# Decay rows of a state-space stage: loaded from scratch memory as broadcasts and masked by GpSimd, in place of TensorE products

## The edit

The cumulative sums, 64 rows (two directions, 32 heads) of 256 numbers, are written once to scratch memory in DRAM. For each group, ScalarE's queue issues four loads, one per head, that bring the two rows of a head to all 128 partitions. GpSimd adds the mask (-1e30) to them, and copies and masks the half that is needed twice. ScalarE then takes the exponential in place, in SBUF. The TensorE products that spread and masked the rows, and the selection columns for them, are gone. The rows' high and low parts are gone too. The buffer of the exponentials is now two buffers of two heads each instead of one. A small change in `gate_sum`'s consumer replaces a semaphore by another one.

```diff
-    ART = at("acs_rows", kb, [P, SEQ], F32R); kb += 2
+    ART = at("acs_rows", kb, [64, SEQ]); kb += 1
...
-    EX = at("ex", 172.5, [P, 2, 768])
+    EX = [at("ex_a", 160, [P, 2, 768]), at("ex_b", 172.5, [P, 2, 768])]
...
+        acs_dram = nc.dram_tensor("acs_scratch", (2, HEADS, SEQ), F32, kind="Internal").ap()
...
-            def ssd_rows(g, r):
-
-                if not (isinstance(g, int) and g == 0 and r == 0):
-                    pe.wait_ge(e_ok, g * 4 + r)
-                for d in range(2):
-                    one = SEL[:, d, r:r + 1].to_broadcast([P, P])
-                    if d == 0:
-                        spans = ((0, 0, 256, 0), (256, 128, 128, 256))
-                    else:
-                        spans = ((0, 0, 256, 128), (256, 0, 128, 256))
-                    for o0, q0, n, m0 in spans:
-                        nc.tensor.matmul(SB[d][:, o0:o0 + n], one, ART[:, q0:q0 + n], start=True, stop=True)
-                        o = nc.tensor.matmul(SB[d][:, m0:m0 + P], IDR[:], NEGR[:, d, :], start=False, stop=True,
-                                             skip_group_check=True)
-                o.then_inc(r_done, 1)
...
             def ssd_hooks(g):
-                return {0: lambda: ssd_cb(g), 1: lambda: (ssd_off(g, 1), ssd_rows(g, 0)), 2: lambda: ssd_rows(g, 1),
-                      3: lambda: (ssd_y(g, 0), ssd_rows(g, 2)), 4: lambda: (ssd_y(g, 1), ssd_rows(g, 3)),
-                      5: lambda: ssd_y(g, 2), 6: lambda: ssd_y(g, 3)}
+                return {0: lambda: ssd_cb(g), 1: lambda: ssd_off(g, 1), 3: lambda: ssd_y(g, 0), 4: lambda: ssd_y(g, 1),
+                        5: lambda: ssd_y(g, 2), 6: lambda: ssd_y(g, 3)}
...
-                for r0 in (0, 32, 64, 96):
-                    d = r0 // 32 % 2
-                    o = act.copy(ART[r0:r0 + 32, :], SB[3][r0:r0 + 32, d * 256:(d + 1) * 256])
+                for d in range(2):
+                    o = act.copy(ART[32 * d:32 * d + 32, :], SB[3][32 * d:32 * d + 32, d * 256:(d + 1) * 256])
                 o.then_inc(cums_ok, 1)
+                act.wait_ge(cums_ok, 5)
+                act.dma_start(acs_dram.rearrange("d h q -> (d h) q"), ART[:]).then_inc(stored, 16)
...
+            def rows_load(g, x):
+
+                if isinstance(g, int) and g == 0:
+                    act.wait_ge(stored, 16)
+                    act.wait_ge(sg_ok, 8)
+                else:
+                    act.wait_ge(m_ok, g * 4 + (2 * x - 2))
+                h0 = g * 4 + 2 * x
+                if not isinstance(g, int):
+                    h0 = act.snap(h0)
+                for r in range(2):
+                    act.dma_start(EX[x][:, r].rearrange("p (d q) -> p d q", d=2)[:, :, 0:SEQ],
+                                  acs_dram[:, bass.ds(h0 + r, 1), :].rearrange("d h q -> h d q")[0].partition_broadcast(P)
+                                  ).then_inc(rows_in[x], 16)
+
             def exps(g, r):
 
-                act.wait_ge(r_done, g * 4 + r + 1)
-                if not (isinstance(g, int) and g * 4 + r < 2):
-                    act.wait_ge(m_ok, g * 4 + r - 1)
-                e = EX[:, r % 2]
-                for d, k, o0, n, to in ((0, 0, 0, 256, 0), (0, 1, 256, P, 256), (1, 0, 256, P, 384), (1, 1, 0, 256, 512)):
-                    o = act.activation(e[:, to:to + n], SB[d][:, o0:o0 + n], ACT.Exp,
+                if r % 2 == 0:
+                    act.wait_ge(masked, g * 2 + (r // 2 + 1))
+                e = EX[r // 2][:, r % 2]
+                for d, k, o0, n in ((0, 0, 0, 256), (0, 1, 256, P), (1, 0, 640, P), (1, 1, 384, 256)):
+                    o = act.activation(e[:, o0:o0 + n], e[:, o0:o0 + n], ACT.Exp,
                                        bias=ACS[:, 1, k, bass.ds(g * 4 + (32 * d + r), 1)])
                 o.then_inc(e_ok, 1)
 
             def ssd_mid(g):
-                return {3: H(cb_out, g), 4: H(exps, g, 0), 5: H(exps, g, 1), 6: H(exps, g, 2), 7: H(exps, g, 3)}
+                mid = {3: H(cb_out, g), 4: H(exps, g, 0), 5: H(exps, g, 1), 6: H(exps, g, 2), 7: H(exps, g, 3)}
+                if not isinstance(g, int) or g < 7:
+                    mid[8], mid[10] = H(rows_load, g + 1, 0), H(rows_load, g + 1, 1)
+                return mid
...
+            def mask(g, x):
+
+                pool.wait_ge(rows_in[x], g * 32 + 32)
+                e = EX[x]
+                neg = CON[:, CAT["neg_f"]:CAT["neg_f"] + 2 * P].rearrange("p (d q) -> p d q", d=2)
+                for r in range(2):
+                    pool.tensor_tensor(e[:, r].rearrange("p (d q) -> p d q", d=2)[:, :, 256:],
+                                       e[:, r, P:P + 512].rearrange("p (d q) -> p d q", d=2)[:, :, 0:P], neg, ALU.add)
+                for d, o0 in ((0, 0), (1, 512)):
+                    o = pool.tensor_tensor(e[:, :, o0:o0 + P], e[:, :, o0:o0 + P],
+                                           neg[:, d].unsqueeze(1).to_broadcast([P, 2, P]), ALU.add)
+                o.then_inc(masked, 1)
+
             group(0, True)
+            mask(0, 0)
+            mask(0, 1)
             with pool.Fori(1, GROUPS) as g:
+                mask(g, 0)
                 group(g)
+                mask(g, 1)
```

More of the change, by code:

```diff
@@ L223, in two_blocks_kernel @@
     IDR = at("ident_r", kb, [P, P], F32R); kb += 0.5
-    NEGR = at("neg_r", kb, [P, 2, P], F32R); kb += 1
     MOD = at("mod", kb, [P, 6, KT]); kb += 0.375
@@ L254, in two_blocks_kernel @@
     AW = at("dt_tmp", 120, [P, 4, 4, 64])
-    A2 = at("dt_a_twice", 126, [P, NT, 2, 64])
+    A2 = at("dt_a", 126, [P, NT, 64])
     DTC = at("dt_cols", 124, [64, 2 * SEQ])
@@ L267, in two_blocks_kernel @@
     CBS = at("cb", 170, [P, NT, SEQ])
-    SEL = at("sel", 172, [P, 2, RH], F32R)
-    ID2 = at("ident_twice", 172.125, [P, 64])
-    EX = at("ex", 172.5, [P, 2, 768])
+    EX = [at("ex_a", 160, [P, 2, 768]), at("ex_b", 172.5, [P, 2, 768])]
     MM = at("m", 178.5, [P, 2, NT, SEQ])
@@ L336, in two_blocks_kernel @@
         sc_ok, xt_act, xt_dve = sem("sc_ok"), sem("xt_act"), sem("xt_dve")
-        gate_in, gate_used, gsum_done, gate_col = [sem(f"gate_in{x}") for x in range(3)], sem("gate_used"), sem("gsum_done"), sem("gate_col")
+        gate_in, gate_used, gsum_done = [sem(f"gate_in{x}") for x in range(3)], sem("gate_used"), sem("gsum_done")
         raw_in = [sem(f"raw_in{s}") for s in range(4)]
@@ L353, in two_blocks_kernel @@
             "ws_turned", "ws_ok", "v_ok", "vstd_ok", "vn_ok", "sg_done", "sg_ok"))
-        gb_ok, yd_ok, cb_done, cbs_ok, yo_done, yo_used, r_done, e_ok, m_ok, y_done, y_ok = (sem(n) for n in (
-            "gb_ok", "yd_ok", "cb_done", "cbs_ok", "yo_done", "yo_used", "r_done", "e_ok", "m_ok", "y_done", "y_ok"))
+        gb_ok, yd_ok, cb_done, cbs_ok, yo_done, yo_used, masked, e_ok, m_ok, y_done, y_ok = (sem(n) for n in (
+            "gb_ok", "yd_ok", "cb_done", "cbs_ok", "yo_done", "yo_used", "masked", "e_ok", "m_ok", "y_done", "y_ok"))
         t_ok, gate_ok, gate_free, tsq_ok, tstd_ok, tn_ok, h_turned, h_hi, h_lo = (sem(n) for n in (
@@ L376, in two_blocks_kernel @@
         stored = sem("stored")
+        rows_in = [sem(f"rows_in{x}") for x in range(2)]
         def full(eng, ph, j, b, i=0, step=1):
@@ L547, in _ @@
                              X1[:, :, j * NCOL:(j + 1) * NCOL]).then_inc(stored, 16)
-            sp.wait_ge(stored, 64)
+            sp.wait_ge(stored, 80)
         @block.tensor
@@ L749, in cums @@
                     for x, (m, s) in enumerate(terms):
-                        o = nc.tensor.matmul(SB[3][:, d * 256 + t * P:d * 256 + (t + 1) * P],
-                                             A2[:, s].rearrange("p k h -> p (k h)"), con(m),
+                        o = nc.tensor.matmul(SB[3][0:64, d * 256 + t * P:d * 256 + (t + 1) * P],
+                                             A2[:, s], con(m),
                                              start=x == 0, stop=x == len(terms) - 1)
@@ L1180, in vec_out @@
                 act.copy(IDR[:], con("ident"))
-                act.copy(NEGR[:], CON[:, CAT["neg_f"]:CAT["neg_f"] + 256].rearrange("p (a b) -> p a b", a=2))
             def xt_out(kt):
@@ L1377, in _ @@
             split_steps(act, hi, "U", cU, 0, {3: v_std}, lambda: [mixed(x) for x in range(4)])
-            split_steps(act, hi, "U", cU + 1, 1, {3: lambda: [mixed(x) for x in range(4, 8)]}, nothing)
+            split_steps(act, hi, "U", cU + 1, 1, {3: lambda: [mixed(x) for x in range(4, 8)],
+                                                  4: lambda: (rows_load(0, 0), rows_load(0, 1))}, nothing)
             split_steps(act, hi, "U", cU + 2, 2, ssd_mid(0), nothing)
@@ L1833, in gate_col_out @@
                 s_ = slice(4 * q, 4 * q + 4)
-                dve.tensor_tensor(MOD[:, 5, s_], SB[q][:, 0:4], vec("b_ada", 32 + 4 * q, 4), ALU.add).then_inc(gate_col, 1)
-                dve.wait_ge(gate_col, q + 1)
+                seq(dve.tensor_tensor(MOD[:, 5, s_], SB[q][:, 0:4], vec("b_ada", 32 + 4 * q, 4), ALU.add))
```

(20 more changed lines are left out.)

## What the kernel has to compute

```python
def _ssd_bidir(xh, Bm, Cm, dt, A, h0f, h0b, with_output):
    flip = lambda t: jnp.flip(t, axis=1)
    y_f, h_f = _ssd(xh, dt[:, :, 0], A[0], Bm, Cm, h0f, with_output)
    y_b, h_b = _ssd(flip(xh), flip(dt[:, :, 1]), A[1], flip(Bm), flip(Cm), h0b, with_output)
    ...
    return y_f + flip(y_b), h_f, h_b
```

## Baseline

| what | before |
|---|---|
| median of three runs | 2098.32 us (2097.26 to 2104.06) |
| the profiled execution | 2097.36 us, its span 2095.6 us |
| TensorE busy | 1997.7 us, 95% of the span |
| VectorE, ScalarE, GpSimd busy | 1235.2, 1040.0, 89.1 us |
| share of TensorE in the chain that ended last | 86% |
| window 660 to 700 us: TensorE, VectorE, ScalarE, GpSimd busy | 40.00, 28.12, 19.59, 3.70 us |
| the same window: share of DMA time, rate | 0.47, 133 GB/s |

### Its profile

The page is one execution under the profiler, slowest core; times in us unless marked ns, Lnnn a source line. Parts: engine busy times, 40 slices in busy tenths (PEclk is TensorE's granted clock), DMA queues, the critical chain, the costliest instruction groups (busy, mean ns, idle before and its releaser), DMA issues.

```text
span 2095.6 us, 29207 instructions
## 1 busy us (share of the span) xinstructions
PE 1997.7 (95%) x11153; PEld 1692.5 (81%) x11153; DVE 1235.2 (59%) x1724; ACT 1040.0 (50%) x1488; POOL 89.1 (4%) x88
## 2 busy tenths in 40 slices
PE   5779999989999999999997999999998999999999
PEld 2457888888888888877887998788888999998887
DVE  1225656677556767657875699656655444444554
ACT  2443332235544555655445665556545466656642
POOL 1000000000001010000000124000000000000000
PEclk9889999999999999999999999999999999999999
DMA  9853323337654444457984535444565655555554
GB/s 348 293 190 113 107 74 86 86 120 241 187 154 132 136 135 131 140 182 272 324 282 129 168 87 177 143 130 140 153 195 149 188 162 162 170 159 163 163 188 162
DMA packets 182684, 352.00 MB, mean 168 GB/s; under 512 B 13592, under 2 KB 15984, under 8 KB 181664
## 3 DMA queue, kind: packets, MB, share of 16 engines
q1 hardware_dynamic: 181872, 349.36, 53.7%
q0 software_dynamic: 624, 0.92, 0.2%
q10 hardware_dynamic: 64, 0.02, 0.0%
HBM read 348.16 MB, written 2.10 MB: 167 GB/s over the span
## 4 chain that ended last, share of the span: by engine, by line
PE 86%; DVE 6%; ACT 4%; DMA 3%; issue 2%; SPq 0%; ACTq 0%; DVEq 0%
PE acc L602 49%; PE acc L581 12%; PE acc L570 12%; DMA raw_first<-in_w_ada 1%; DVE w_lo L1773 1%; PE side L847 1%; PE side L966 1%; DMA x_in<-in_ctx 1%; PE side L838 1%; DVE conv L1920 1%; ACT w_hi L1163 1%; PE side L728 1%; PE side L823 1%; PE side L994 1%; PE side L656 1%
## 5 line engine op out<-in xcount | busy, mean ns | idle before, releaser
L1773 DVE TENSOR_TENSOR w_lo<-raw,w_hi 128x1024 fp32r<-128x1024 f32 (+2 forms) x560 | 677.7, 1216 | 524.4 <-ACT w_hi L1163 517.0
L1163 ACT CAST w_hi<-raw 128x1024 fp32r<-128x1024 f32 (+2 forms) x560 | 573.8, 1032 | 591.1 <-PE acc L602 361.7
L602 PE MATMUL acc<-w_hi,h_hi 128*128 128x512 f32 (+1 forms) x1312 | 523.2, 399 | 6.2 <-DVE w_lo L1773 6.2
L602 PE MATMUL acc<-w_hi,h_lo 128*128 128x512 f32 (+1 forms) x1312 | 510.1, 389 | 0.0
L602 PE MATMUL acc<-w_lo,h_hi 128*128 128x512 f32 (+1 forms) x1312 | 508.8, 388 | 0.0
L602 PEld LDWEIGHTS acc<-w_hi,h_hi 128*128 128x128 f32 x1312 | 247.6, 189 | 54.6 <-issue 3.8
L602 PEld LDWEIGHTS acc<-w_hi,h_lo 128*128 128x128 f32 x1312 | 246.9, 188 | 52.3
L602 PEld LDWEIGHTS acc<-w_lo,h_hi 128*128 128x128 f32 x1312 | 247.8, 189 | 46.4
L581 PE MATMUL acc<-h_hi,w_hi 128*128 128x256 f32 x896 | 258.5, 288 | 8.9 <-DVE w_lo L1773 8.7
L581 PE MATMUL acc<-h_lo,w_hi 128*128 128x256 f32 x896 | 254.1, 284 | 0.0
L581 PE MATMUL acc<-h_hi,w_lo 128*128 128x256 f32 x896 | 254.1, 284 | 0.0
(11 more groups left out here) (371 smaller groups left out, 2134.1 us busy)
## 6 DMA issues: line engine op xcount, KB each, us to landing
raw<-in_w_in SPq DMA_DIRECT2D x192, 512.0 KB, 3.9
raw<-in_w_in_odd SPq DMA_DIRECT2D x128, 512.0 KB, 3.7
raw<-in_w_in_even SPq DMA_DIRECT2D x96, 512.0 KB, 3.7
raw_first<-in_w_ada SPq DMA_DIRECT2D x64, 512.0 KB, 7.4
raw<-in_w_out SPq DMA_DIRECT2D x64, 512.0 KB, 6.3
gate_w<-in_w_ada SPq DMA_DIRECT2D x32, 512.0 KB, 6.7
raw<-in_w_out_even SPq DMA_DIRECT2D x32, 512.0 KB, 4.7
raw<-in_w_out_odd SPq DMA_DIRECT2D x32, 512.0 KB, 4.5
```

The costliest lines, as they stand in the source:

```text
L602: o = nc.tensor.matmul(ACC[b][:, 0:n], l, r, start=first and kk == 0 and m == 0, stop=last and kk == 1 and m == 2)
L1163: act.copy(WHI[:, u % 4, :, 0:n], RAW[:, u % 4, :, 0:n]).then_inc(hi_ready, 1)
L1773: dve.tensor_tensor(WLO[:, u % 4, :, 0:n], RAW[:, u % 4, :, 0:n], WHI[:, u % 4, :, 0:n].bitcast(F32), ALU.subtract).then_inc(lo_ready, 1)
```

## Timing with the edit

The kernel now needs 1.1% less time.

The changed kernel took 2074.87 us in the median (2073.72 to 2082.68, four runs), against 2097.92 us (2097.26 to 2104.06, four runs) before: a ratio of 0.9891, 95% interval 0.9875 to 0.9907, or 23 us less. The profiled execution took 2073.72 us, its span 2071.9 us.

What follows compares the result with a forecast made beforehand. The prediction took TensorE's matmul queue to bound the eight state-space chunks: 2098 us, less 28 us for the removed products, plus 3 us for late masks and a tight VectorE, gives 2073 us, range 2067 to 2088 us.

Steps and rivals of the forecast that it cites:

- 28 us of TensorE time taken out: In the eight state-space chunks, removing the row and mask products saves 32 x 0.88 = 28 us if TensorE stays full.
- 3 us given back: Allowance of 3 us for both the next group's late first mask and a tight VectorE.
- What bounds the stage: In the eight state-space chunks the matmul queue bounds the kernel; one head's eight row and mask products take 0.85 to 0.90 us.
- Where it would be given back: The next group's first mask, ahead of the C-B copies, ends 1 to 3 us late against nearly 2 us slack.
- VectorE's share of the 3 us: VectorE becomes tight: a rounding and a head take some 3.6 us, against TensorE's 3.65 us per unit; 3 us covers both.
- The other side: Broadcast pairs need over 10 us to land, each group stalls TensorE 4.5 us, time 2106 us; chance of slower 0.09.

## Afterwards

### Why the prediction was right, and which terms it mis-sized

The forecast was 2073 us, from 28 us of TensorE time taken out and 3 us given back. The kernel took 2074.87 us. The mechanism was the one forecast. That the number came so close is in part luck, as several terms were off in opposite directions.

- **What bounds the stage: right.** The forecast said that the matmul queue bounds the state-space stage and that a head's eight products for spreading and masking the decay rows are pure queue time there. With products of the same shapes put back, read by nothing and awaited by nothing, the kernel took 2102.4 us against 2099.5 us for the kernel before on the same chip (2097.9 and 2074.9 us were the pair of the measured change), and the stage took 248.7 us against 249.5 before and 224.7 after. This is the main cause of the measured outcome: 256 products fewer, 3.62 us a group (31.79 us before, 28.17 us after where nothing stalls), 29.0 us in eight groups. The forecast had 28. That the exponentials no longer wait for TensorE earned 0.7 us at most. The forecast put TensorE's waits before the change at a few hundredths of a microsecond in every window; in two groups of the kernel before the chain goes through the exponentials and the group is 0.35 us longer (32.14 us).
- **Where it would be given back: right place, wrong sizes.** The forecast named the mask that stands ahead of the copies for the next C-B products, in GpSimd's order. It put a pair of loads at 4 to 6 us, four additions at 3 to 4 and the copies at 2.8, with the loads issued 6 us before VectorE's sum. From this it had the mask end 1 to 3 us after the sum; its own terms add up to 1 to 4. At the five stalled starts the pair landed 6.5 to 7.7 us after its second issue, the mask took 4.7 to 5.2 us and the copies 1.2 to 1.7 us. The first load went out 8.6 to 8.8 us before the sum was done, earlier than forecast, and the mask still ended 3.4 to 4.9 us after it. The copies were read rightly, at 1.22 and 1.40 us, where they start with the sum; behind the mask they meet other work of VectorE. TensorE lost 4.55 us at five starts, 4.8 us with the slower C-B products of the last group, where the forecast took off 3. With the copies put ahead of the mask, seven groups took 197.9 us instead of 201.75. With the in-place half of the first mask done twice, the kernel took 2098.4 us. Both show that the chain of load, mask and copies sets those starts; how much of its length is due to VectorE beside it they do not show.
- **VectorE's share of the 3 us: wrong.** The forecast held VectorE's rounding and a head's work (3.6 us) to be as long as TensorE's new time per unit (3.65 us) and feared waits. In the changed kernel's chain the head products follow the weight products without a gap, and between 600 and 880 us its trace lists no wait of TensorE but the one for GpSimd's copies. The near tie cost nothing.
- **The other side: not near in the form forecast, but near.** The strongest way to a slower kernel that the forecast named was a pair that takes over 10 us to land. It took up to 7.7. But 1.3 to 2.5 us more of GpSimd's work in each group were enough to undo the gain (2098.4 us), as the doubled mask showed.

Put together with the measured terms: 2097.9 - 29.0 - 0.7 + 4.8 = 2073.0 us. The remaining 1.9 us are inside the spread of the runs (2073.72 to 2082.68); 1.0 us of them stands in the trace ahead of the stage.

Why the first two starts of the loop are in time and the other five are not can be read from GpSimd's lines, at a start without a stall and at one with (start us, length us, work):

```profile
642.68 1.43 POOL L2543 TENSOR_TENSOR ex_a<-ex_a,con 128x256 f32<-128x256 f32 x2 [26.13 <-DMA ex_a<-acs_scratch]
644.07 3.48 POOL L2546 TENSOR_TENSOR ex_a<-ex_a,con 128x256 f32<-128x256 f32 x2
647.49 0.40 POOL L2528 COPY grp_bc<-bT 128x256 f32 x1
647.83 0.40 POOL L2529 COPY grp_bc<-cT 128x256 f32 x1
...
729.48 1.45 POOL L2543 TENSOR_TENSOR ex_a<-ex_a,con 128x256 f32<-128x256 f32 x2 [17.69 <-DMA ex_a<-acs_scratch]
730.88 3.40 POOL L2546 TENSOR_TENSOR ex_a<-ex_a,con 128x256 f32<-128x256 f32 x2
734.24 0.86 POOL L2528 COPY grp_bc<-bT 128x256 f32 x1
735.04 0.86 POOL L2529 COPY grp_bc<-cT 128x256 f32 x1
```

From the start of the mask to the end of the copies it is 648.23 - 642.68 = 5.55 us in the first case, with the C-B products at 648.95 us: 0.7 us to spare. At the second it is 735.90 - 729.48 = 6.42 us, and 6.4 us at all five stalled starts. The mask also begins later in its group, by 0.3 to 1.2 us (22.2 to 23.1 us into it against 21.9). 0.9 and 0.3 to 1.2 us, less the 0.7 us to spare, are the 0.5 to 1.3 us lost at each. At four of the five, the 0.9 us is the two copies (0.86 us each instead of 0.40). At the first, one copy is 0.86 us and the mask makes up the rest. The stalls stand at the ends of the chunks M0 to M3 and S0, in which VectorE also multiplies by the gates (L2089); U2 and U3, without a stall, have no such work.

The lines of VectorE beside either pair of copies:

```profile
646.87 0.68 DVE L2042 TENSOR_TENSOR t<-acc,t 128x512 f32<-128x512 f32 x1
...
733.62 2.02 DVE L2089 TENSOR_TENSOR t<-t,gate_tmp 128x512 f32 x2
```

A copy is 0.40 us beside an addition that reads one operand from PSUM, and 0.86 us beside the gate products, which read both from SBUF. Beside VectorE's rounding (L1773), which also reads two tensors in SBUF, the same two copies are longer still. This is the kernel with the copies ahead of the mask, and the kernel before has the same lengths:

```profile
700.72 1.22 POOL L2528 COPY grp_bc<-bT 128x256 f32 x1 [17.63 <-DVE y L2076]
701.89 1.40 POOL L2529 COPY grp_bc<-cT 128x256 f32 x1
```

The Trainium skill, page "SBUF — State Buffer", section "SBUF: two separate sides", states that a VectorE operation with two SBUF inputs and a GpSimd operation that reads SBUF exclude each other for a whole instruction. By that rule the trace agrees in kind: the copies lengthen with VectorE's two-operand work in SBUF, and the in-place additions took 1.57 us on the first pair of heads, beside VectorE's roundings, and 0.90 us on the second. No run took VectorE's work away, so its part in the 4.5 us is argued and not shown.

### What to carry to other kernels

Where a queue is full, small products that only move or mask data cost their full queue time, and a nearly idle engine is a good place for them. But look at the order on that idle engine: a step that releases the full queue should stand ahead of steps whose results are wanted later. Here it stood behind a load and a mask, and swapping two lines gave back 3.9 us of the stage in the trace; the ratios of the timed runs (0.9884 against 0.9891, with overlapping intervals) could not tell so little. To issue a load earlier, look first at what frees its buffer: with the load placed about 3 us earlier, it went out about 1 us earlier, when the wait for its buffer ended. And do not read the price of a step off the place where it stood: the two copies took 2.6 us beside VectorE's rounding and 0.7 to 1.7 us elsewhere.

### What the runs showed of the hardware that was not expected

- Loads that spread two rows of 1 KB to 128 partitions landed late for their size: 256 KB each, in pairs, 6.3 and 5.7 us in the median, where loads of 512 KB of weights took 4.3 us in the same kernel, and 3.9 us in the kernel before.
- One GpSimd copy of 128 x 256 float32 took 0.40, 0.86, 1.22 or 1.40 us, by the work of VectorE that stood beside it. One in-place addition of that size had means of 1.57 and 0.90 us in the same kernel.
- With the doubled mask, TensorE's granted clock fell to 0.50 after three of the seven waits (3.70, 2.69 and 2.46 us), and at the last of them four products took 1.77 us instead of 0.86. After a wait of 3.27 us in the same trace it stayed at 1.00, so the length of the wait alone does not tell. In the changed kernel, with waits of up to 1.3 us, it stayed at 1.00 at all five starts.
